# Letting GpSimd's queue of loads start without waiting for a block of rows

**Profile.** One profiled execution on the slowest core, in us unless ns is written; L12 is line 12 of the kernel. 1 busy time (PEld: TensorE's weight loads), 2 busy tenths in 40 slices (PEclk: granted clock), 3 DMA queues, 4 the chain that ended last, 5 costly groups with the idle time before them and its releaser, 6 DMA issues.

```text
span 274.4 us, 5564 instructions; the slowest of 8 cores (269.4 to 274.4 us)
## 1 busy us (share of the span) xinstructions
PE 252.8 (92%) x1859; PEld 125.5 (46%) x1859; DVE 156.0 (57%) x268; ACT 167.0 (61%) x265; POOL 89.7 (33%) x92
## 2 busy tenths in 40 slices
PE   4876698999998999999999999999999899999994
PEld 1344343543355454445554446544457444444441
DVE  1565633225979994117988413557455405899842
ACT  2729767567998978589916665663874248244200
POOL 0486000374368781101875300011230006262110
PEclk9999999999999999999999999999999779999999
DMA  5699999999995204000137700552400000653133
GB/s 151 199 226 238 190 189 170 163 214 241 294 253 220 86 2 78 1 2 0 79 130 208 227 0 33 204 190 88 154 2 7 23 0 7 222 195 130 76 156 154
DMA packets 11373, 35.70 MB, mean 130 GB/s; under 512 B 2000, under 2 KB 2544, under 8 KB 11201
## 3 DMA queue, kind: packets, MB, share of 16 engines
q1 hardware_dynamic: 7119, 24.35, 26.0%
q0 software_dynamic: 4080, 10.88, 21.7%
q10 hardware_dynamic: 146, 0.11, 0.4%
HBM read 34.67 MB, written 11.21 MB: 167 GB/s over the span
## 4 chain that ended last, share of the span: by engine, by line
PE 63%; DMA 12%; DVE 6%; POOL 6%; ACT 6%; issue 5%; SPq 0%; DVEq 0%; ACTq 0%; POOLq 0%
PE B L494 25%; PE B L595 15%; PE B L508 9%; DMA win<-w_in 9%; DMA xb<-xh 3%; PE BS L542 3%; POOL pta L1000 3%; PE BO L562 2%; POOL ptb L1000 2%; DVE dT L834 2%; PE B L570 1%; PE B L471 1%; PE B L518 1%; ACT PT L761 1%; DVE hn L790 1%
## 5 line engine op out<-in xcount | busy, mean ns | idle before, releaser
L494 PE MATMUL B<-hT,win 128*128 128x512 bf16 x408 | 99.9, 387 | 2.6 <-DMA win<-w_in 1.4
L595 PE MATMUL B<-wout,mixT 128*128 128x512 bf16 x256 | 62.4, 379 | 0.0
L494 PEld LDWEIGHTS B<-hT,win 128*128 128x128 bf16 x408 | 38.1, 99 | 47.6 <-issue 9.4
L1015 POOL TENSOR_TENSOR mixt<-og,sga 128x512 bf16<-128x512 f32 x16 | 23.2, 1451 | 79.1 <-DVE og L876 42.1
L761 ACT ACTIVATE PT<-BS 128x1024 bf16<-128x1024 f32 x32 | 32.7, 1023 | 21.8 <-PE BO L562 11.3
L1000 POOL TENSOR_TENSOR pta<-uT 128x527 f32<-128x527 f32 x16 | 19.4, 1215 | 75.6 <-ACT uT L730 30.4
L595 PEld LDWEIGHTS B<-wout,mixT 128*128 128x128 bf16 x256 | 22.7, 98 | 25.2 <-issue 3.2
L861 DVE TENSOR_TENSOR PT<-PT,cstf 128x1024 bf16<-128x1024 bf16 x32 | 27.1, 848 | 11.7 <-ACT PT L761 11.7
L819 DVE SCALAR_TENSOR_TENSOR qTn<-B,cstf,lnb 128x512 bf16<-128x512 f32 x16 | 12.0, 749 | 35.0 <-ACT lnb L755 34.9
L508 PE MATMUL B<-win,hT 128*128 128x512 bf16 x128 | 30.6, 379 | 0.0
L790 DVE SCALAR_TENSOR_TENSOR hn<-xb,st,nwb_s 128x1024 bf16<-128x1024 f32 x16 | 23.3, 1454 | 5.1 <-ACT st L695 4.9
(11 more groups left out here) (141 smaller groups left out, 309.7 us busy)
## 6 DMA issues: line engine op xcount, KB each, us to landing
xb<-xh SPq DMA_DIRECT2D x12, 512.0 KB, 9.8
yb<-xh SPq DMA_DIRECT2D x12, 512.0 KB, 5.4
y<-yb SPq DMA_DIRECT2D x12, 512.0 KB, 3.0
win<-w_in POOLq DMA_DIRECT2D x9, 512.0 KB, 23.9
xb<-xh POOLq DMA_DIRECT2D x4, 512.0 KB, 11.6
wout<-w_out POOLq DMA_DIRECT2D x8, 256.0 KB, 41.2
y<-xb SPq DMA_DIRECT2D x3, 512.0 KB, 2.6
nks<-ck SPq DMA_DIRECT2D x3, 256.0 KB, 7.6
```

Source lines behind the costliest of these rows:

```text
L494: ins = h.matmul(bank[:, 0:T], win[:, j, k, :], H[:, k, 0:T], start=(k == 0), stop=(k == 7))
L595: ins = h.matmul(bank[:], mixT[src % 2][:, m, b * 128:(b + 1) * 128], wout[:, m, nh * 512:(nh + 1) * 512], start=(m == 0), stop=(m == 7))
L1015: h.tensor_tensor(out=mixt[:], in0=og[:], in1=sga[:, b, :], op=ALU.mult).then_inc(s_mixa, 1)
```

**Timings so far.**

| | us |
|---|---|
| Time, median of 3 runs | 275.42 (275.14 to 275.8) |
| The profiled execution | 275.94 |
| Span of its slowest core (core 3) | 274.4 |
| Spans of its 8 cores | 269.4 to 274.4 |
| TensorE matmuls busy, core 3 | 252.8 (92%) |
| VectorE, ScalarE, GpSimd busy | 156.0, 167.0, 89.7 |
| DMA moved, core 3 | 35.70 MB, mean 130 GB/s |

**Computes.**

```python
def _rms(x, w):
    xf = x.astype(jnp.float32)
    r = xf * lax.rsqrt(jnp.mean(xf * xf, axis=-1, keepdims=True) + EPS)
    return (r * w.astype(jnp.float32)).astype(x.dtype)

z = _rms(x, norm_w) @ w_in      # 1024 -> 2304: q 512 | k 128 | v 128 | gate_a 512 | u 512 | gate_p 512
q, k = _rms(q, q_norm_w), _rms(k, k_norm_w)          # per head of 64
a = sliding_window_attention(q, k, v, sinks)         # window 128, blocks of 128 queries
p = (trailing_mean(u, 2/4/8/16) - u) @ w_pool * pool_scale
y = x + concat(a * silu(gate_a), p * silu(gate_p)) @ w_out
```

**Modification.** The one wait at the head of GpSimd's list of loads is taken out. It held all of them until block 1 of the rows (`xb[1]`) had landed. The order of the loads and the waits ahead of blocks 5 to 8 stay.

```diff
@@ -958,7 +958,6 @@
             pool = Queue(h)
             h.memset(onesb[:], 1.0).then_inc(s_ones, 1)
             h.memset(Vall[:, :, :, 64:66], 1.0).then_inc(s_ones, 1)
-            pool.wait_ge(s_xb[1], 16)
             for what, n in LOADS:
                 if what == "w":
                     h.dma_start(out=win[:, 2 * n:2 * n + 2], in_=w_in[:, 2 * n:2 * n + 2]).then_inc(s_win[n], 16)
```

**Forecast.** The prediction took the DMA to bound the first 45 us. With about 0 up to 20 us and 1 to 2 us credited to TensorE by 42.61 us, it summed 275.4 - 1.7 = 273.7 us, range 272.4 to 276.0.

**Outcome.** The kernel now needs 0.85% more time.

The change made the kernel slower: 278.04 us median against 275.28 us for the kernel before in the same comparison, a ratio of 1.0085 with a 95% interval of 1.0049 to 1.0122. At 275.4 us that is 2.3 us (0.0085 x 275.4). One of the six executions of the changed kernel, at 313.73 us, fell into a slower state of the chip, and as ratios are formed from fast executions alone, this one is not the quotient of the two medians. The profiled execution took 278.4 us; its slowest core is core 4, with a span of 276.9 us.

A forecast was written before the change was run, and what follows sets the result against it.

The forecast's parts named there:

- The DMA's idle time: Fourth to eighth 1.5 us slices: DMA idle for 2.0 slices, 3.0 us, which an earlier start of GpSimd's loads can use.
- the last piece: w_in piece whose matmuls start at 42.61 us after a 1.10 us wait; to come at most some 3 us forward.
- the freed time: Of the 3 us of DMA, TensorE is credited with 1 to 2 us by 42.61 us, mostly reaching the end.
- The delay of the blocks: Row blocks 0 to 3, sharing engines with about 1.27 MB of GpSimd's loads, land 1 to 2 us later.
- the part up to 20 us: Start of the kernel, with later row blocks, first projection and earlier halo: gives about 0 in the sum.
- stays near 18.9 us or comes a little later: Start of the first projection, though the last of the first four transposes moves from 16.73 to about 18.3 us.
- The way to the other side: Blocks 0 to 3 late by 3 us or more, first projection 2 us later: about 276.6 us; slower had chance 0.21.

**Why the prediction was wrong.**

The prediction was 273.7 us, a fall of 1.7 us, and the time rose by 2.3 us (ratio 1.0085, 1.0049 to 1.0122).

**The main cause.** Without the hold (the wait that was taken out) piece 0 of w_in, the first 512 KB of the input weights, a load that is cast from f32, shares the DMA engines with blocks 2 and 3 of the rows. Block 3 reaches ScalarE 4.9 us later (17.1 instead of 12.3 us, medians of the cores). TensorE, which in its fixed order can do nothing else before block 3 is transposed, rests for up to 3.8 us and starts its real work some 3.5 us later, and on half of the cores it falls from 2.4 to 1.2 GHz just as the real work begins: the 16 matmuls of the first projection take 3.62 us instead of 1.91 on the slowest core, and the steps behind them are slowed too. With 13 more dummy matmuls in those rests, which kept the clock up, and nothing else changed, the ratio was 1.0022 instead of 1.0085, so about 1.7 of the 2.3 us are the clock's (with room for 0.3 to 3.1). The other 0.6 us can't be told from nothing in the time, which the slowest core sets. The average core does show the late rows by themselves: with the clock kept up its span was still 2.0 us above the kernel before. With the hold put back ahead of piece 0, so that only the constants start early, the loss was gone altogether (0.9948).

**The DMA's idle time was there and was filled: right.** The prediction read 3 us of it from the slices before 13.5 us. The hole closed, and in the first 60 us no core waited for a piece of w_in any more (2.9 us on the slowest core before). The pieces came forward by less than 3 us, though: the one for which TensorE had waited until 42.61 us landed 1.3 us earlier by the median of the cores (39.2 against 40.5). It was not the last piece, as the prediction has it, but the fifth of nine in the queue; the ninth landed at 54.7 us on the slowest core before.

**That the freed time would reach TensorE: wrong in kind.** The step was "of the 3 us of DMA I credit TensorE with 1 to 2 by 42.61 us". The pieces did stop being what TensorE waited for, but the rows had become the limit, and at the end of the prologue the slowest core was 3.7 us behind (53.7 instead of 50.1 us). Pieces that lie ready are worth nothing while the rows that they are to be multiplied with are missing.

**The delay of the blocks: the step that failed first.** The prediction had "I estimate 1 to 2 us later" for all four blocks, from 1.27 MB of loads that come in between, and so put the part up to 20 us at about 0 in its sum. Blocks 0 and 1 were not delayed, block 2 was by 2.7 us and block 3 by 4.9 us, and that part became a loss of 3.3 us on the slowest core. The term was mis-sized in two ways. The bytes were counted as they land: piece 0 holds the engines for 3.2 us by the 161 GB/s of cast loads, where as much in rows takes under 2. That the kind of load counts and not its landed bytes was shown by exchange: with piece 0 let through early and the halo's rows held back, block 3 was 5.0 us late and the kernel slower (1.0086); with the two exchanged it was 2.5 us late and the kernel faster than before (0.9942). Why such a load takes longer, the cast, the double bytes read or the smaller packets, stays open. And one figure for all four blocks hides that the last of them bore most of it. The Trainium skill ("DMA: Bandwidth & Descriptors", Queues, rings and completion order) says that an engine takes turns between the queues that have work; this case agrees: the sample rows, issued on the other queue at 2.89 us and so behind block 3 (2.44 us), landed before it (15.8 against 17.1 us, medians of the cores).

**That the first projection "stays near 18.9 us or comes a little later": wrong.** It started at 22.2 us on the slowest core, and by the median at 21.0 instead of 17.4.

**The clock was left out.** The prediction takes matmuls at their duration before. That TensorE's rests would grow followed from its own late blocks, and the number of dummy matmuls in them is fixed; what the longer rests do to the clock was not asked.

**The way to the other side was right in its first half.** It said that blocks late by 3 us or more would delay the first projection by 2 us, and with the waits ahead of blocks 5 to 8 the pieces of w_in, and give 276.6 us. The late blocks and the late first projection are what was measured. The pieces of w_in did not come late and no core waited for one, and the fall of the clock, which made about 1.7 of the 2.3 us, is not in it.

**What stays open.** The slowest core of the profiled run was 3.7 us behind at 50 us and 2.5 us behind at the end. Which of the later waits gave back the 1.2 us was not tried; the slowest cores of the two runs are different ones. Nor was it tried why the two kernels that start a small part early (the constants alone, or they and the halo) gain 0.5%; an earlier piece 0 in the one and earlier halo rows in the other are in their traces, but neither was taken alone.

**What to carry to other kernels.**

Before filling idle time of the DMA ahead of the first matmul, ask which load ends the wait, and what that one shares the engines with, not how many bytes move in all. Cost a cast load by the time that it holds the engines (here an estimated 3.2 us for 0.52 MB landed, about twice that of plain rows), and choose the order so that plain, short loads go early: the constants alone, or they and the halo, gave 0.5% where the full release lost 0.85%. When a rest of TensorE grows, count the clock too, and size the dummy matmuls that fill such rests again after a change of the start.

**What was not expected of the hardware.**

- Loads cast from f32 to bf16 landed at 161 GB/s with all 16 engines busy, against 290 to 355 GB/s for plain loads; the busy share alone shows no difference between them.
- With two queues at work, the four blocks of one were not slowed alike: blocks 0 and 1 came as early as before, block 2 2.7 us later (median 12.9 against 10.2 us), block 3 4.9 us later.
- The clock did not fall on all cores alike in one execution of the change: with a rest of 2.08 us ahead of the transposes of block 3 core 3 ran the first projection at the lower clock (3.62 us, granted clock 0.50 from 20 to 24 us), with one of 2.58 us core 6 ran it at the upper (2.14 us, 1.00).
